# Reordering the mixer of a one-core hybrid block: V, Q and K first, attention between halves of the convolved projections, the output projection inside the state-space scan

**Trace summary.** How to read it: one execution, slowest core, us unless ns; L and a number is a source line. 1 busy time by engine, 2 the same in 40 slices (tenths; PEclk the granted TensorE clock), 3 DMA queues, 4 the chain that set the end, 5 groups by cost and what they waited for, 6 DMA issues and landing times.

```text
span 1447.9 us, 19607 instructions
## 1 busy us (share of the span) xinstructions
PE 1322.8 (91%) x7316; PEld 591.7 (41%) x7316; DVE 475.2 (33%) x1167; ACT 262.2 (18%) x423; POOL 101.7 (7%) x122
## 2 busy tenths in 40 slices
PE   4999986996999999989999999999999999999785
PEld 3877864883333333222222322322332232233364
DVE  6736668356732112111111211111121111112463
ACT  4242445230101101000000100000010000001334
POOL 1000000000000100110000001100000110000000
PEclk8999987997999999999999999999999999999988
DMA  7412341215999999999999999999999999998931
GB/s 208 143 57 87 117 162 31 62 60 207 383 366 403 416 415 418 418 404 417 418 415 417 417 418 417 418 417 415 417 417 418 416 417 414 415 417 346 350 130 44
DMA packets 107707, 460.72 MB, mean 318 GB/s; under 512 B 18976, under 2 KB 31928, under 8 KB 74288
## 3 DMA queue, kind: packets, MB, share of 16 engines
q1 hardware_dynamic: 100800, 442.81, 76.7%
q0 software_dynamic: 6720, 16.80, 3.0%
q10 hardware_dynamic: 144, 0.52, 0.1%
HBM read 449.99 MB, written 14.68 MB: 321 GB/s over the span
## 4 chain that ended last, share of the span: by engine, by line
PE 61%; DMA 22%; DVE 8%; SPq 4%; ACT 3%; issue 1%; POOL 0%; ACTq 0%; POOLq 0%; DVEq 0%
PE ps L1279 42%; DMA ring<-in_w_up_dram 19%; PE ps L1040 7%; PE ps L1187 4%; SPq L503 2%; PE ps L1257 2%; DMA ring<-in_w_down_dram 2%; SPq L495 2%; PE ps L1392 1%; DVE xres L1951 1%; DMA y_rows<-zs,scatter_idx 1%; DVE att_s L1635 1%; DVE in_lo L1453 1%; PE ps L1007 1%; DMA ring<-y_rows 1%
## 5 line engine op out<-in xcount | busy, mean ns | idle before, releaser
L1279 PE MATMUL ps<-ring,qkT 128*64 128x512 f32 (+1 forms) x2944 | 587.1, 599 | 36.2 <-DMA ring<-in_w_up_dram 35.7
L1279 PEld LDWEIGHTS ps<-ring,qkT 128*64 128x64 f32 (+1 forms) x2944 | 163.6, 129 | 419.3 <-issue 332.9
L1279 PE MATMUL ps<-ring,xbcT 128*64 128x512 f32 (+1 forms) x1856 | 296.1, 510 | 3.7 <-DMA ring<-in_w_down_dram 3.7
L1736 DVE TENSOR_SCALAR qkT<-ps 128x512 f32<-128x512 f32 (+2 forms) x32 | 26.4, 825 | 512.5 <-PE ps L1279 512.4
L1279 PEld LDWEIGHTS ps<-ring,xbcT 128*64 128x64 f32 (+1 forms) x1856 | 91.0, 125 | 186.3 <-issue 164.4
L663 POOL DMA_INDIRECT y_rows<-zs,scatter_idx x46 | 46.5, 1012 | 870.9 <-ACT zs L904 449.6
L890 ACT ACTIVATE qkT<-ps 128x512 f32<-128x512 f32 (+2 forms) x33 | 23.3, 707 | 357.3 <-PE ps L1257 357.3
L1691 DVE TENSOR_REDUCE slot_tok<-ps 128x1 f32<-128x2 f32 (+1 forms) x34 | 5.5, 161 | 226.0 <-PE ps L1251 226.0
L895 ACT ACTIVATE xbcT<-ps 128x512 f32<-128x512 f32 (+2 forms) x32 | 22.5, 704 | 304.4 <-PE ps L1257 304.4
L653 POOL DMA_INDIRECT zs<-hn_rows,gather_idx x48 | 49.8, 1037 | 381.3 <-issue 347.1
L904 ACT ACTIVATE zs<-ps 128x512 f32<-128x512 f32 (+2 forms) x32 | 22.5, 704 | 271.8 <-PE ps L1279 263.7
(11 more groups left out here) (330 smaller groups left out, 1171.7 us busy)
## 6 DMA issues: line engine op xcount, KB each, us to landing
ring<-in_w_up_dram SPq DMA_DIRECT2D x256, 1024.0 KB, 20.3
ring<-in_w_down_dram SPq DMA_DIRECT2D x128, 1024.0 KB, 24.6
ring<-in_w_in_dram SPq DMA_DIRECT2D x12, 1024.0 KB, 10.3
ring<-y_rows SPq DMA_DIRECT2D x4, 2048.0 KB, 7.8
ring<-in_w_out_dram SPq DMA_DIRECT2D x4, 1024.0 KB, 12.3
ring<-in_w_ple_gate_dram SPq DMA_DIRECT2D x4, 1024.0 KB, 10.5
xres<-in_x_dram SPq DMA_DIRECT2D x4, 512.0 KB, 6.8
hn_rows<-work SPq DMA_DIRECT2D x4, 512.0 KB, 2.6
```

The costliest lines, as they stand in the source:

```text
L1279: last = mm(ps[p * g.rows:(p + 1) * g.rows, bank, 0:n], stationary, moving[:, p * n:(p + 1) * n], start=start, stop=stop, skip_group_check ...
L1736: v.tensor_scalar(gate, ps[:, 0:banks, 0:BANK:2], SWIGLU_LIMIT, None, ALU.min).then_inc(gate_clamped, 1)
```

**Timings so far.**

| what | value |
|---|---|
| time before, median of 3 runs (lowest to highest) | 1450.54 us (1449.39 to 1451.69) |
| the profiled execution: its own time, span of its trace | 1449.77 us, 1447.9 us |
| TensorE busy, mean granted clock | 1322.8 us (91%), 0.968 of full speed |
| VectorE, ScalarE, GpSimd busy | 475.2 us, 262.2 us, 101.7 us |
| DMA | 460.72 MB, mean 318 GB/s |

**Reference program.**

```python
h = rms_norm(x, g_mix[i], NORM_EPS)
proj = h @ w_in[i]                       # 1024 x (512 z, 1024 xBC, 8 dt, 512 q, 512 k, 512 v)
y_ssd = ssd_mixer(z, xbc, dt, ...)       # silu(conv(xbc)), 4 chunks of 128 tokens, state carried on
y_att = diff_attn_mixer(q, k, v, ...)    # 4 heads, two softmaxes each, 4 blocks of 128 queries
x = x + jnp.concatenate([y_ssd, y_att], axis=-1) @ w_out[i]
x = x + moe_ffn(rms_norm(x, g_ffn[i], NORM_EPS), w_router[i], ..., w_down[i], b_down[i])
gate = jax.nn.sigmoid(rms_norm(x, g_ple[i], NORM_EPS) @ w_ple_gate[i])
x = x + (p[i] @ w_ple_proj[i]) * gate
return rms_norm(x, g_final, NORM_EPS)
```

**Patch.** V, then Q and K, dt, then xBC and last z are projected. V starts when two of four tiles of tokens are normalised; the gain row is spread over the partitions by two products instead of a broadcast load. Each xBC group is cut in two halves, and one unit of attention runs between two halves. VectorE takes both softmaxes of a unit in one mask and one maximum, and weights in one operation in place of two. The SSD chunks come after attention, between the z groups and the output projection. That is now made in two-part operands like the input's: 24 products of 512 columns for each half row of a tile; the output weights and both mixers' transposed rows are split, and VectorE adds each half to the residual. The ring holds the attention's rows in slot 3 and the biases in slots 9 and 10, so the first expert's up weights, but for one slot, are loaded when the output projection has ended. The diff, cut:

```diff
+        G_V, G_QK, G_XBC, G_Z, N_GROUPS = 0, NT, NT + 2 * AH, NT + 2 * AH + CT, 2 * NT + 2 * AH + CT
+        V_CHUNKS, QK_CHUNK, XBC_CHUNK, Z_CHUNKS = (0, 1), 2, 6, (10, 11)
+        G_IN = [G_QK] * 2 + [G_QK + 2 * m + 2 for m in range(8)] + [N_GROUPS] * 2
...
+            for c in range(3):
+                sp.wait_ge(in_lo_ready, IN_CHUNKS - IN_RING + c + 1)
+                load_out(c)
             sp.wait_ge(projected, N_GROUPS)
-            for c in range(4):
-                load_dense(OUT_SLOT + c, w_out_v, WCOL * c)
-
-            sp.wait_ge(mix_turned, NT)
-            sp.dma_start(wrt, w_router.rearrange("o (k p) e -> p (o k) e", p=P)).then_inc(router_loaded, 16)
-            sp.dma_start(gffn, g_ffn.to_broadcast([P, D])).then_inc(gain_loaded, 16)
-
-            sp.wait_ge(attended, UNITS)
+            load_out(3)
             for q in range(PIECES):
                 rows = slice(q * E, (q + 1) * E)
                 sp.dma_start(bias_rows[rows, 0:2 * D], b_up[0]).then_inc(bias_rows_loaded, 16)
                 sp.dma_start(bias_rows[rows, 2 * D:3 * D], b_down[0]).then_inc(bias_rows_loaded, 16)
-
+            load_down(0, 3)
+            sp.wait_ge(mix_turned, NT)
+            load_up(0, O_SLOT)
...
+            sp.wait_ge(mixed, 2 * NT)
+            for k in (0, 1, 2, 4):
+                load_up(0, k)
+            store_hn(NT - 1)
+            for k in (5, 6, 7):
+                load_up(0, k)
+            load_down(0, 0)
+            sp.wait_ge(bias_ready, 1)
+            load_down(0, 1)
+            load_down(0, 2)
...
+            exp_unit(0)
+            for u in range(UNITS):
+                if u + 1 < UNITS:
+                    exp_unit(u + 1)
+                copy_w(u)
+                if u % AH == 2 and u > AH:
+                    square_o(u // AH - 1)
+                elif u % AH == 3 and u < UNITS - 1:
+                    split_in(IN_PARTS + QK_CHUNK + AH + u // AH)
+            for half in range(2):
+                act.wait_ge(conv_done, AH * (half + 1))
+                nc.scalar.activation(xbcT[:, half * AH:(half + 1) * AH, :], xbcT[:, half * AH:(half + 1) * AH, :],
+                                     ACT.Silu).then_inc(conv_silu, 1)
+            square_o(NT - 1)
...
+            copy_group(G_Z)
+            split_out(0)
             act.wait_ge(o_mean, 1)
+            split_out(1)
+            copy_group(G_Z + 1)
             nc.scalar.activation(o_sum[:], o_sum[:], ACT.Sqrt).then_inc(o_root, 1)
-            for b in range(NT):
-                copy_o(b)
-
-            def norm_mixed(j):
-                act.wait_ge(mixed_added, j + 1)
-                square_of_tile(NT + j, j)
-                root_of_tile(NT + j)
-
-            norm_mixed(0)
+            exp_seg(0)
+            copy_group(G_Z + 2)
+            norm_y(0)
+            copy_group(G_Z + 3)
+            copy_mix("o", 1, 0)
+            copy_mix("o", 2, 1)
+            split_out(2)
+            exp_seg(1)
+            split_out(3)
+            copy_mix("o", 3, 0)
+            copy_mix("o", 4, 1)
+            copy_mix("y", 5, 0)
             act.wait_ge(bias_rows_loaded, 16 * 2 * PIECES)
+            act.wait_ge(attended, UNITS)
             nc.scalar.activation(bias_tab, bias_rows[0:PIECES * E, :], ACT.Copy).then_inc(bias_piece, 1)
-            norm_mixed(1)
+            norm_y(1)
+            exp_seg(2)
+            copy_mix("y", 6, 1)
             act.wait_ge(bias_rest, 1)
             for q in range(1, PIECES):
                 rows = slice(q * E, (q + 1) * E)
                 nc.scalar.activation(bias_tab[rows, :], bias_rows[rows, :], ACT.Copy).then_inc(bias_piece, 1)
-            norm_mixed(2)
+            norm_y(2)
+            exp_seg(3)
+            copy_mix("y", 7, 0)
             act.wait_ge(bias_rest, 2)
             rows = slice((PIECES - 1) * E, PIECES * E)
             nc.scalar.activation(bias_tab[rows, :], bias_rows[rows, :], ACT.Copy).then_inc(bias_ready, 1)
-            norm_mixed(3)
+            norm_y(3)
...
+            for a in range(2):
+                last = mm(ps[:, 2 + a, :], ones[0:1, :], gmix_row[:, a * BANK:(a + 1) * BANK], start=True, stop=True)
+            last.then_inc(gain_spread, 1)
+            turn_rows(0, 0)
+            turn_rows(0, 1)
+            project(G_V)
+            turn_rows(0, 2)
+            project(G_V + 1)
+            turn_rows(0, 3)
+            project(G_V + 2)
...
+            def project_half(n):
+                project(G_XBC + n // 2, range(n % 2 * KD // 2, (n % 2 + 1) * KD // 2))
+            project_half(0)
+            pe.wait_ge(proj_copied, G_XBC)
+            score(0)
+            score(1)
+            for u in range(UNITS):
+                if u + 2 < UNITS:
+                    score(u + 2)
+                if u + 1 < 2 * CT:
+                    project_half(u + 1)
+                turn_w(u)
+                if u:
+                    attend(u - 1)
+            attend(UNITS - 1)
...
+            def mix(j, h):
+                pe.wait_ge(mix_copied, NT + j + 1)
+                if j >= 1 and h == 0:
+                    pe.wait_ge(mixed_added, 2 * j)
+                bank = ps[:, (j + h + 1) % 2, :]
                 for c in range(4):
-                    w = dense(OUT_SLOT + c)
-                    for k in ks:
-                        last = mm(ps[:, 2 * (j % 2) + c // 2, (c % 2) * WCOL:(c % 2 + 1) * WCOL],
-                                  hT[:, k, j * P:(j + 1) * P], w[:, k, :], start=(k == 0 and c % 2 == 0),
-                                  stop=(k == KD - 1), skip_group_check=True)
-                return last
-
-            for c in range(4):
-                pe.wait_ge(slot_loaded[OUT_SLOT + c], 16)
-
-            pe.wait_ge(expd, 2 * UNITS)
-            project_mix(0, range(XT))
+                    if j == 0 and h == 0:
+                        pe.wait_ge(out_lo_ready, c + 1)
+                    for f in range(2):
+                        x_hi, x_lo = [x[:, 2 * (c % 2) + f, j * P:(j + 1) * P] for x in (oT if c < 2 else yT)]
+                        w_hi, w_lo = [w[:, f * D + h * BANK:f * D + (h + 1) * BANK] for w in (out_hi[c], out_lo[c])]
+                        for part, (x, w) in enumerate(((x_hi, w_hi), (x_lo, w_hi), (x_hi, w_lo))):
+                            last = mm(bank, x, w, start=(c == 0 and f == 0 and part == 0), stop=(c == 3 and f == 1 and part == 2))
+                last.then_inc(mixed, 1)
+            project(G_Z)
+            project(G_Z + 1)
+            ssd_turn(0)
+            project(G_Z + 2)
+            ssd_sum(0)
+            project(G_Z + 3)
             turn_o(0)
             turn_o(1)
-            for j in range(NT):
-                pe.wait_ge(mix_copied, NT + j + 1)
-                if j >= 2:
-                    pe.wait_ge(mixed_added, j - 1)
-                last = project_mix(j, range(XT if j == 0 else 0, KD))
-                last.then_inc(mixed, 1)
-                if j == 0:
-                    turn_o(2)
-                    turn_o(3)
-                if j >= 1:
-                    turn_rows(1, j - 1)
+            ssd_turn(1)
+            turn_o(2)
+            turn_o(3)
+            turn_y(0)
+            mix(0, 0)
+            ssd_sum(1)
+            mix(0, 1)
+            ssd_turn(2)
+            turn_y(1)
+            mix(1, 0)
+            ssd_sum(2)
+            mix(1, 1)
+            ssd_turn(3)
+            turn_y(2)
+            mix(2, 0)
+            ssd_sum(3)
+            mix(2, 1)
+            turn_y(3)
+            turn_rows(1, 0)
+            mix(3, 0)
+            turn_rows(1, 1)
+            mix(3, 1)
...
+            def conv(t):
+                dve.wait_ge(projected, G_XBC + t + 1)
+                u = ps[:, t % 2, :]
+                link(v.tensor_scalar(xbcT[:, t, :], u, convw_t[:, CONV - 1, t:t + 1], convb_t[:, t:t + 1], ALU.mult, ALU.add))
+                for k in range(CONV - 1):
+                    back = CONV - 1 - k
+                    ins = v.scalar_tensor_tensor(xbcT[:, t, back:T], u[:, 0:T - back], convw_t[:, k, t:t + 1],
+                                                 xbcT[:, t, back:T], ALU.mult, ALU.add)
+                    if k < CONV - 2:
+                        link(ins)
+                ins.then_inc(conv_done, 1)
+            def max_unit(u):
+                b = u // AH
+                nk = (b + 1) * P
+                dve.wait_ge(scored, u + 1)
+                s = ps[:, 2 + 2 * (u % 2):4 + 2 * (u % 2), :]
+                link(v.tensor_tensor(s[:, :, b * P:nk], s[:, :, b * P:nk], attmask[:].unsqueeze(1).to_broadcast([P, 2, P]), ALU.add))
+                if u >= 2:
+                    dve.wait_ge(weighed, u - 1)
+                v.tensor_reduce(out=att_s[:, u % 2, 0:2], in_=s[:, :, 0:nk], axis=AX, op=ALU.max, negate=True).then_inc(maxed, 1)
+            def weigh(u):
+                nk = (u // AH + 1) * P
+                a = att_s[:, u % 2, :]
+                dve.wait_ge(expd, 2 * u + 2)
+                link(v.reciprocal(a[:, 5:6], a[:, 3:4]))
```

(253 more changed lines are left out.)

434 lines of the change are left out of this document (162 added, 272 removed).

**After the run.** New time over old: 1.0285, so slower.

The changed kernel takes 1491.38 us (1489.65 to 1492.81), beside 1449.97 us for the kernel before in the same runs: slower, ratio 1.0285 (95% interval 1.0268 to 1.0303), some 41 us. The profiled execution has a span of 1488.6 us.

What follows compares the result with a forecast made beforehand. The prediction took the mixers as one serial stretch before the experts' weight stream: 94 + 84 + 148 - 317 = +9 us, less 2 us for waits counted twice, giving 1457 us, range 1431 to 1478 us.

Steps and rivals of the forecast that it cites:

- one stretch of three: Mixers up to the end of the output projection, counted as three stretches after the change: 94, 84 and 148 us.
- The sign: Whole kernel: slower by over 0.2% at chance 0.50, faster by over 0.2% at 0.36, within 0.2% at 0.14.
- the attention between the projection's halves: Second stretch: 16 units sharing VectorE with eight convolutions and three splits, 84 us in all, ending at 178 us.
- the first stretch: V, Q, K and dt projections: 13 groups of 5.5 us, starting near 21 us, done near 94 us.
- 2 us that the forecast took off for waits counted twice: Sum of the three stretches: 2 us taken off the +9 us for waits counted twice.
- the last stretch: z, scan and output projection: 148 us, about 108 us of it TensorE, ending near 325 us.
- one serial stretch: Mixers up to the experts: serial, so the change is worth its shift of the output projection's end, at 317.1 us.
- The tail between the output projection and the first expert: Behind the output projection: expected to keep its length.
- an estimated 10.5 us for two units: Attention stretch: VectorE waits for each second half, TensorE for each weighting; 10.5 us for two units, 84 us in all.
- some 32 us a chunk: Last stretch: VectorE's decay work, two splits and bias subtractions precede the splits each tile's products need; 32 us a chunk.
- strongest case for a faster kernel: Last stretch: decay and splits hide behind products, 120 us, kernel about 1430 us; chance of over 0.2% faster 0.36.

**Why the prediction missed: one stretch of three was sized right, the interleave was not.**

The forecast was 1457 us (1431 to 1478), slower by 7 us; measured were 1491.38 us, slower by 41 us. The sign and the kind of cause were right, the size and the range were not. Of the 34 us that were missing, 20 lie in the attention between the projection's halves and 10 in the first stretch. The rest is 2 us that the forecast took off for waits counted twice, which no run shows, and a tail that grew by 2.7 us.

**The main cause.** The kernel is slower because VectorE, which works through its program in order, is asked for two things in the wrong order. It convolves a projected group at once after a unit's weighting, while TensorE has only begun the group's second half; and in the last stretch it does the next chunk's decay work (8 us) and a bias subtraction (3.3 us) ahead of the 0.7 us split for which the output products wait. Beside a kernel before of 1452.17 us, the changed kernel with the convolution one unit later took 1468.2 us (ratio 1.011, unaltered 1.0285), with the split moved ahead for two tiles 1476.85 us (1.0175), and with both 1450.03 us (0.999). No work was taken out in any of these, so the two orders are worth 43 us, all of the loss. With both put right the change still gains nothing: TensorE idles 25 us in the last stretch and 3 us in the attention, where before it idled 16 us in the attention and under 1 us in the scan and the output projection together.

**Where the change acts.** The forecast said that the mixers are one serial stretch and that the experts' part keeps its length whatever comes before. It held: the output projection ended 39 us later (356.1, before 317.1 us) and the kernel 41 us later. The tail between the output projection and the first expert was to stay and grew from 31.2 to 33.9 us; the first gather of rows, 6.6 us, now ends last in the chain, at a DMA share of 0.92 (before 0.53), since ten of the first expert's twelve weight loads are issued in that tail. That the loads slow the gather was not tested by itself.

**First stretch, forecast to end at 94 us, ended at 104 us.** Its 13 groups (V, Q, K and dt) were counted at the full rate from 21 us on. They did start at 20.9 us. TensorE then waited 5.2 us for ScalarE to copy the first V group out of PSUM and 0.7 us for split weights, made two sets of transposes of 0.9 us, and ran its first products, and those behind the long wait, 0.43 us apart instead of 0.23. ScalarE's timeline (start us, length us) shows what stood ahead of that copy (line 751):

```profile
36.45 1.02 ACT L737 ACTIVATE h_hi<-ps 128x1024 fp32r<-128x1024 f32 x1 [5.34 <-PE ps L1049]
37.37 0.25 ACT L776 ACTIVATE wdt_hi<-wdt 128x64 fp32r<-128x64 f32 x1
37.52 1.90 ACT L745 ACTIVATE in_hi<-ring 128x2048 fp32r<-128x2048 f32 x1
39.43 1.28 ACT L778 ACT_TABLE_LOAD   x1
40.73 0.21 ACT L778 ACTIVATE alog<-alog 128x8 f32<-128x8 f32 x1
40.97 1.08 ACT L751 ACTIVATE vt<-ps 128x512 f32<-128x512 f32 x2
```

The copy lets the third V group start, and the first V group had ended near 29 us. The copy stands in ScalarE's program behind four other jobs and a table load, and the first of these (line 737) itself waited 5.34 us for TensorE. The forecast had counted TensorE's products and not the queue of the engine that frees their banks.

**Attention, forecast 84 us, took 104.1 us: the term that was mis-sized.** The mechanism was named (VectorE waits for each second half of a projected group, TensorE for each weighting), at an estimated 10.5 us for two units; it was 13 us. VectorE was busy 8.5 of these 13 us, so the estimate left some 2 us for waits, and the wait for the second half alone was 3.5 us (28.0 us in eight). TensorE waited 18.6 us for weightings. The waits also cost clock, which the sum left out: TensorE was busy 82.9 us in this stretch at a granted clock of 0.90, and 74.4 us at 0.98 for the same products once the convolution had been moved. The forecast also never asked what the stretch would take without any interleave: with the eight groups first and the 16 units alone behind them it was 88.9 us. The interleave was thus a loss of 15 us as ordered, and a gain of 12 us (77.0 against 88.9 us) with the convolution one unit later; the whole kernel took 1478.9 us without the interleave and 1468.2 us with it in that order.

The Trainium skill states the rule behind it, in PSUM — Partial Sum Buffer, section "Engine vs sequencer instructions": the queues of ScalarE, VectorE and GpSimdE are strict FIFO. The trace agrees: VectorE stood 28.0 us before its convolutions, and in one of these places it stood until 148.9 us, while the scores of the unit that comes next in its program had been made near 144.8 us.

**Last stretch, forecast 148 us, took 148.0 us.** Here the forecast named what stands ahead of each tile's split in VectorE's program, at some 32 us a chunk, and the sum held: the first output products of the first three tiles start 32.0 and 31.5 us apart (258.1, 290.1, 321.6 us). The stretch is 105.5 us of TensorE's work and 42.5 us of idle time, with three waits of up to 11.7 us for the split of the scan's rows and one of 12.4 us for a split of the attention's rows. That it came out to the microsecond is partly luck: with this stretch unaltered and only the convolution before it moved, it took 151.6 us. The forecast's strongest case for a faster kernel, that decay work and splits would hide behind the products, did not come; with the order changed for two of the four tiles the stretch was still 131.2 us. In the kernel before the same scan filled its waits with Q, K and V groups that waited for nothing of it, and TensorE was busy 80.5 of 80.9 us. The change filled them with output products that hang on the scan's own rows. That this filling is why 25 us of idle time are left with both orders put right is argued from the program and not tested.

**What the change did gain** was spent by this. An output tile of plain float32 products took 13.82 us (32 products in the program, which the trace shows as 64), in two parts 10.9 us (two halves of 5.46 us), 12 us over four tiles; attention's VectorE work fell from 43.7 to 37.8 us, as the run with the attention by itself shows.

**What to carry to other kernels.**

Work put into another chain's gaps helps only if neither engine has to wait inside it: on an engine that works in order, put the consumer of a product one turn behind its start, and put short operations that release another engine ahead of long ones that it does not need yet. Filling should rather come from work that is independent of the chain it fills; the kernel before did that, though no run here tests it alone. To size an interleave, write down both engines' order through one whole period and compare the result with the sum of the parts done apart; here the two differed by 15 us in the wrong direction.

**What the hardware showed beyond that.**

A wait of some microseconds between engines can cost twice, through TensorE's clock. After a wait of 11.6 us for a split in the last stretch the products start 0.43 us apart, and 0.23 us apart from 294.1 us on, which is 1.2 and then 2.4 GHz:

```profile
290.13 0.80 PE L1247 MATMUL ps<-out_hi,oT_hi 128*128 128x512 f32 x1 [11.60 <-DVE yT_lo L1704]
290.72 0.63 PE L1247 MATMUL ps<-out_hi,oT_lo 128*128 128x512 f32 x1
291.15 0.63 PE L1247 MATMUL ps<-out_lo,oT_hi 128*128 128x512 f32 x1
...
294.06 0.39 PE L1247 MATMUL ps<-out_hi,oT_hi 128*128 128x512 f32 x1
294.28 0.40 PE L1247 MATMUL ps<-out_hi,oT_lo 128*128 128x512 f32 x1
```

The 24 products of this half took 7.5 us, those of the next half, with no wait before them, 5.46 us: 2 us more. After a wait of 1.4 us for the split, in the kernel with the split moved ahead, the same products started 0.23 us apart again. But the 2 us are not simply there to be had: in that kernel two of the long waits were gone, and TensorE was busy 105.1 us in the stretch, before 105.5 us, since the scan's sums then stood behind new waits and ran at the lower level.

The Trainium skill, TensorE: Matmul & The Clock Gate, section "Wait — 56ns, not 53.3ns?", gives 426.7 ns between products of 512 columns at 1.2 GHz and 215.7 ns at 2.4 GHz. The trace agrees at the lower clock (0.43 us). At the full one it does not quite: these two-part products, each with a weight load of its own, take 0.227 us (24 in 5.46 us), and for this kernel that figure counts. Why they are 5% slower stays open.
